# Decoder trunk with experts: new SBUF offsets of the matmul operands, and another order of the weight loads ahead of the routing

## The diff under test

Three things are changed. The persistent tiles are packed to 32 bytes instead of 128, and several of them are placed at chosen offsets modulo 256 bytes: the slots 64 bytes after the place of `x_tok`, `xs_hi` and `xs_lo`, `pick` 64 bytes before it with rows of 1024 bytes, `br_hi` and `br_lo` at it, `pick_t` 64 bytes after `y_hi` and `y_lo`. The shared expert's up weights `shw` move from slot 3 to the second half of slot 1 and are loaded during the last mixer pieces. The expert loads around the routing are reordered: the first half of slot 3 is loaded once the mixer's last remainders are written, its second half after the layer norm, and the second half of slot 1 only after the shared up products.

```diff
--- before.py
+++ after.py
@@ -125,17 +125,18 @@
           sh_w1, sh_w3, sh_w2, ln2_g, ln2_b, out):
     with ExitStack() as ctx:
 
-        place = [(nc.sbuf_base + 127) // 128 * 128]
+        place = [(nc.sbuf_base + 31) // 32 * 32]
 
         def at(name, shape, dt, offset):
             return nc.alloc_sbuf_tensor_at(name, [P] + shape, dt, offset=offset)
 
         def keep(name, shape, dt=F32):
             t = at(name, shape, dt, place[0])
-            place[0] += (int(np.prod(shape)) * 4 + 127) // 128 * 128
+            place[0] += (int(np.prod(shape)) * 4 + 31) // 32 * 32
             return t
 
         x_tok = keep("x_tok", [T, D])
+        X_REST = place[0] % 256
         xs_hi = keep("xs_hi", [KD, S], R32)
         xs_lo = keep("xs_lo", [KD, S], R32)
         tab = keep("tab", [TAB_KEPT])
@@ -152,8 +153,12 @@
         eps = keep("eps", [2])
         rounds_i = keep("rounds_i", [1], I32)
 
+        def skip_to(rest):
+            place[0] += (rest - place[0]) % 256
+
         UNIT = H * S * 4
         slot_at, slots = [], []
+        skip_to(X_REST + 64)
         for i in range(SLOTS):
             slot_at.append(place[0])
             slots.append(keep(f"weights{i}", [2, 2, KD * FE]))
@@ -188,7 +193,7 @@
         wlo = at("wlo", [RING, PB, CW], R32, slot_at[2] + RING * PB * CW * 4)
 
         raw = at("raw", [RING, PB, CW], F32, slot_at[3])
-        shw = at("shw", [2, KD, FE], F32, slot_at[3])
+        shw = at("shw", [2, KD, FE], F32, slot_at[1] + 4 * UNIT)
         lnp1 = at("lnp1", [2, D], F32, slot_at[3] + 4 * UNIT)
         small_w = at("small_w", [3, H, P], F32, slot_at[3] + 4 * UNIT)
         qk = at("qk", [4, 2 * S], F32, slot_at[3] + 6 * UNIT)
@@ -199,6 +204,7 @@
         pool_b = at("pool_b", [H, S], F32, place[0] - UNIT)
         merged = keep("merged", [4, 2 * S])
         one_a2 = at("one_a2", [H, S], F32, place[0] - 2 * UNIT)
+        skip_to(X_REST)
         br_hi = keep("br_hi", [2, KB, S], R32)
         br_lo = keep("br_lo", [2, KB, S], R32)
         tmp1 = keep("tmp1", [2 * S])
@@ -213,7 +219,7 @@
         place[0] = r3
         y2_hi = at("y2_hi", [4, 512], R32, slot_at[0])
         y2_lo = at("y2_lo", [4, 512], R32, slot_at[0] + 2 * UNIT)
-        pick_t2 = at("pick_t2", [2, S], R32, slot_at[0] + 4 * UNIT)
+        pick_t2 = at("pick_t2", [2, S], R32, slot_at[0] + 4 * UNIT + 64)
         xt = at("xt", [KD, S], F32, place[0])
         xg = keep("xg", [KD, QUAD, SPAN])
         y_place = place[0]
@@ -221,8 +227,10 @@
         y_lo = keep("y_lo", [4, 512], R32)
         shared_h = at("shared_h", [2, S], F32, y_place)
         shw2 = at("shw2", [2, D], F32, y_place + 2 * UNIT)
-        pick = keep("pick", [T, QUAD, CAP], R32)
+        skip_to(X_REST - 64)
+        pick = keep("pick", [T, S], R32)[:, :, 0:QUAD * CAP].rearrange("p t (e c) -> p t e c", c=CAP)
         pick_w = keep("pick_w", [T, QUAD, SPAN])
+        skip_to(y_place + 64)
         pick_t = keep("pick_t", [2, S], R32)
         m_sg = keep("m_sg", [2, 2 * P])
         m_t = keep("m_t", [2, 2 * P])
@@ -431,23 +439,25 @@
                 wait_alone(sp, br_ready, l, 6)
                 for v in range(4):
                     gl_pieces(2, 0, v)
-                    if v % 2 == 0:
-                        up_load(1, v // 2, 2)
+                    if v == 0:
+                        up_load(1, 0, 2)
+                    elif v == 2:
+                        for j, w in enumerate((sh_w1, sh_w3)):
+                            sp.dma_start(shw[:, j], w[l].rearrange("(q k) f -> q k f", k=KD)).then_inc(sh_in.sem, 16)
                 for a in range(8):
                     piece(l, w_out[l].rearrange("(k q) c -> q k c", q=P)[:, 2 * (a % 4):2 * (a % 4) + 2, (a // 4) * OW:(a // 4 + 1) * OW],
                           P_OUT + a, rows=wide_rows)
 
                 sp.wait_ge(lo_even.sem, lo_even(l, N_PIECES // 2))
                 sp.wait_ge(lo_odd.sem, lo_odd(l, N_PIECES // 2))
-                for j, w in enumerate((sh_w1, sh_w3)):
-                    sp.dma_start(shw[:, j], w[l].rearrange("(q k) f -> q k f", k=KD)).then_inc(sh_in.sem, 16)
+                up_load(3, 0, QUAD)
                 sp.wait_ge(used.sem, used(l, N_PIECES))
                 sp.dma_start(shw2[:], sh_w2[l].rearrange("(j q) d -> q j d", q=P)).then_inc(sh2_in.sem, 16)
                 down_load(2, 0)
                 sp.wait_ge(ln.sem, ln(l, 12))
+                up_load(3, 1, QUAD)
                 sp.wait_ge(sh_ps.sem, sh_ps(l, 2))
-                up_load(3, 0, QUAD)
-                up_load(3, 1, QUAD)
+                up_load(1, 1, 2)
 
                 def second_and_down(b, r, e):
```

## What the kernel has to compute

```python
for l in range(DEPTH):                       # DEPTH = 2
    m = token_mixer(x, ...)                  # x @ w_in -> retention, pooling, RG-LRU branches
                                             # sum of gates * (branch @ w_branch), then @ w_out
    x = layer_norm(ALPHA * x + m, ln1_g[l], ln1_b[l])
    f = moe_ffn(x, router_w[l], ...)         # 64 experts, 8 per token, and one shared expert
    x = layer_norm(ALPHA * x + f, ln2_g[l], ln2_b[l])

# an expert, or the shared expert:
h = silu(x @ w1) * (x @ w3)                  # w1, w3: 1024 x 256
y = h @ w2                                   # w2: 256 x 1024
```

## Where the time went without the edit

| | |
|---|---|
| median of 3 runs | 1465.45 us (1465.1 to 1467.17) |
| the profiled execution | 1466.98 us, span 1465.2 us |
| granted TensorE clock | 0.997 of full speed |
| TensorE busy | 1442.4 us, 98% |
| VectorE, ScalarE, GpSimd busy | 41%, 29%, 19% |
| DMA | 496.57 MB, 339 GB/s over the span |

### One profiled run, no edit

How to read it: one execution, slowest core, us unless ns; L and a number is a source line. 1 busy time by engine, 2 the same in 40 slices (tenths; PEclk the granted TensorE clock), 3 DMA queues, 4 the chain that set the end, 5 groups by cost and what they waited for, 6 DMA issues and landing times.

```text
span 1465.2 us, 22881 instructions
## 1 busy us (share of the span) xinstructions
PE 1442.4 (98%) x8733; PEld 943.2 (64%) x8733; DVE 593.5 (41%) x973; ACT 418.2 (29%) x614; POOL 275.7 (19%) x214
## 2 busy tenths in 40 slices
PE   9999999999999999999999999999999999999997
PEld 8999998444544454455499999984454445444543
DVE  5867347222232223223358773472222222322234
ACT  4375453111121122112243754531112111211121
POOL 5654442000000000000066544410000000000000
PEclk9999999999999999999999999999999999999999
DMA  8566775899999999999766667668999999999994
GB/s 289 190 208 219 241 238 206 345 405 420 421 422 422 422 422 421 422 422 420 280 220 219 216 199 249 200 255 344 422 421 421 422 422 422 422 422 422 420 421 180
DMA packets 131636, 496.57 MB, mean 339 GB/s; under 512 B 6129, under 2 KB 74986, under 8 KB 81898
## 3 DMA queue, kind: packets, MB, share of 16 engines
q1 hardware_dynamic: 131544, 495.60, 85.9%
q10 hardware_dynamic: 18, 0.01, 0.0%
HBM read 494.53 MB, written 1.05 MB: 338 GB/s over the span
## 4 chain that ended last, share of the span: by engine, by line
PE 84%; issue 7%; POOL 5%; DVE 3%; POOLq 0%; ACT 0%; DVEq 0%
PE bank L781 30%; PE bank L791 15%; PE bank L815 8%; PE bank L763 8%; PE bank L491 6%; PE bank L493 6%; PE bank L492 6%; POOL wlo L343 2%; PE bank L747 1%; PE bank L801 1%; PE bank L806 1%; POOL pooled L1155 1%; POOL lam_t L1112 0%; POOL lam_t L1111 0%; DVE x_tok L1287 0%
## 5 line engine op out<-in xcount | busy, mean ns | idle before, releaser
L781 PE MATMUL bank<-weights,xg 128*64 128x512 f32 x2048 | 445.0, 593 | 0.0
L781 PEld LDWEIGHTS bank<-weights,xg 128*64 128x64 f32 x2048 | 146.9, 137 | 291.5 <-issue 291.2
L791 PE MATMUL bank<-weights,m_ht 128*64 128x512 f32 x1024 | 227.2, 596 | 0.7 <-ACT m_ht L1046 0.7
L491 PE MATMUL bank<-xs_hi,wlo 128*128 128x256 f32 x768 | 219.6, 286 | 8.3 <-DVE wlo L343 4.8
L492 PE MATMUL bank<-xs_lo,whi 128*128 128x256 f32 x768 | 218.2, 284 | 0.0
L493 PE MATMUL bank<-xs_hi,whi 128*128 128x256 f32 x768 | 218.1, 284 | 0.0
L343 POOL TENSOR_TENSOR wlo<-raw,whi 128x1024 fp32r<-128x1024 f32 x70 | 174.8, 2499 | 190.1 <-ACT whi L890 187.0
L890 ACT ACTIVATE whi<-raw 128x1024 fp32r<-128x1024 f32 x144 | 150.5, 1060 | 174.4 <-PE bank L493 135.2
L1189 POOL TENSOR_TENSOR pick_w<-pick,weight 128x224 f32<-128x224 f32 x64 | 34.5, 560 | 848.9 <-PE bank L806 832.2
L1617 DVE TENSOR_TENSOR m_t<-bank,m_sg 128x256 f32<-128x256 f32 x64 | 27.2, 425 | 356.2 <-ACT m_sg L1042 356.2
L1612 DVE SCALAR_TENSOR_TENSOR y_lo<-bank,slot_gate,y_hi 128x512 fp32r<-128x512 f32 x128 | 96.1, 751 | 165.8 <-ACT y_hi L1050 165.8
(11 more groups left out here) (246 smaller groups left out, 1639.9 us busy)
## 6 DMA issues: line engine op xcount, KB each, us to landing
weights<-in_exp_w_dram SPq DMA_DIRECT2D x192, 2048.0 KB, 18.4
raw<-in_w_in_dram SPq DMA_DIRECT2D x104, 512.0 KB, 4.7
raw<-in_w_branch_dram SPq DMA_DIRECT2D x24, 512.0 KB, 4.1
raw<-in_w_out_dram SPq DMA_DIRECT2D x16, 512.0 KB, 3.8
shw<-in_sh_w_dram SPq DMA_DIRECT2D x6, 1024.0 KB, 5.2
lnp<-in_ln_g_dram SPq DMA_DIRECT2D x4, 512.0 KB, 7.6
lnp<-in_ln_b_dram SPq DMA_DIRECT2D x4, 512.0 KB, 9.1
tab<-in_tables_dram SPq DMA_DIRECT2D x2, 766.0 KB, 7.2
```

The source lines that it names most:

```text
L491: nc.tensor.matmul(o, a_lo, b_hi, start=start, stop=False, skip_group_check=True)
L781: mm = nc.tensor.matmul(bank[UP_BANK[X]][64 * e:64 * e + 64, :], xg[:, k, 2 * X + e], slots[n % SLOTS][:, :, e, k * FE:(k + 1) * FE], star ...
L791: mm = nc.tensor.matmul(bank[Y_BANK[i]][64 * e:64 * e + 64, :], m_ht[:, X, j, 64 * e:64 * e + 64], slots[n % SLOTS][:, X, e, j * D + half ...
```

## On the chip

The kernel now needs 0.56% less time.

| | before | after |
|---|---|---|
| median | 1465.45 us (1465.1 to 1470.14, 5 runs) | 1459.0 us (1456.05 to 1459.84, 5 runs) |
| ratio to before, 95% interval | | 0.9944 [0.9927, 0.9961] |
| the profiled execution | 1466.98 us, span 1465.2 | 1459.12 us, span 1457.3 |
| granted clock | 0.997 | 0.997 |

The account below looks back on a forecast made before the run. The prediction took TensorE to bound the kernel, in the experts only just ahead of the DMA. Mixer products (8.3 us) and gathers (5.1 us) gave 13.4 us together, so 1452 us, range 1426 to 1468.

Parts of the forecast that it names:

- TensorE bounds the time: Expert stretches and second half of the mixer: TensorE is busy without a gap and sets the time, in the experts only just.
- A mixer product: Fully busy mixer stretches: about 2,080 products start every 120 ns instead of 107; 4 to 5 ns of each goes, 8.3 us.
- The gathers: Expert steps: 1,024 gathers of 224 columns start every 111.7 ns instead of 94; 4 to 5 ns of each goes, 5.1 us.
- the pace of the up products: Expert up products: 214.5 ns per 512 columns, 0.419 ns a column, taken as the pace mixer products and gathers should reach.
- The loads gain nothing by themselves but make room for faster experts: Loads around the routing: no gain alone, but experts can end up to 7 us earlier per layer, enough for the gathers' 2.6.
- The way to a slower time: DMA writes 64 bytes off run 2% slower, experts end 2 to 3 us later per layer: 1471 us; chance of slower 0.11.

Follow-up runs that it names:

- run 2: Not a run label: these words belong to "DMA writes that run 2% slower", the forecast's way to a slower time.

## Review

### Why the prediction was right in direction and about twice too large

The measured outcome, 1465.45 to 1459.0 us, has one main cause: modulo 128 bytes, the mixer's weight pieces now lie 64 bytes off from the operand that they meet in TensorE. With that one offset alone the kernel took 0.9959 [0.9944, 0.9973] of the time before; with the whole change 0.9944 [0.9927, 0.9961]; with the new load order alone 0.9998 [0.9988, 1.0007]; with every tile moved by 64 bytes and all distances kept 1.0 [0.9991, 1.001].

**TensorE bounds the time: right.** It is busy for 98% of the span before and after. What shortens its products shortens the kernel; loads that come earlier do not: with the new load order alone the kernel took 1466.19 us, against 1467.19 for the kernel before beside it.

**A mixer product (256 columns, started every 120 ns) loses 13 ns, of which a 64-byte distance takes away 4 to 5 ns, 8.3 us in all: right in size.** Over the 3,014 product starts of the mixers that lie 112 to 122 ns after the one before, the mean fell from 119.9 to 116.1 ns, 3.9 ns. That is 11.6 us of product time, of which 9.2 us shows in the stretches ahead of the experts. Part of the rest went into waits: TensorE's waits for `wlo`, the remainders of the weight pieces, rose from 5.3 to 7.7 us. The 192 products of 512 columns at the mixers' ends went the other way, from 227 to 229 ns each. The estimate was close partly by luck: it was argued from the difference between mixer and gather products, and that difference had another cause.

**The gathers (the products with `pick`, 224 columns) lose 18 ns each, and 5 ns of it can be taken away, 5.1 us: wrong; this is the step that failed.** They start every 111.6 ns before and after, and every 111.5 ns with only `pick` and `pick_t` moved. I had charged them for their 224 columns at the pace of the up products, 94 ns, and called the rest loss. But every gather product also loads 128 weight columns. With three of four products cut to 112 columns the pace was still 111.4 ns, so it is not set by the streamed columns, and an offset that eases the stream frees nothing. That the load sets it is argued and not shown, as no run changed the load's width. The Trainium skill, "TensorE: Matmul & The Clock Gate", section "LDWEIGHTS (loading the stationary operand)", puts a weight load at its columns divided by 1.2 per nanosecond, 107 ns for 128. The measured 111.4 ns agree within 5 ns. The up products were the wrong yardstick, for the mixer's 13 ns as for the gathers' 18: they load 64 columns each, and in the trace they start two by two, 6 ns apart, with 423 ns to the next pair, so that 214.5 ns is half of a pair's time and not the time of one product after another.

**The adds, the products with `pick_t` over 512 columns: left out, and they lose.** With `pick_t` 64 bytes off from `y` they start every 232.9 ns instead of 230, one of the experts' steps takes 29.12 instead of 29.07 us, and the experts give back 1.4 us. With the new places of `pick` and `pick_t` alone the kernel took 1.0013 [1.0004, 1.0023] of the time before.

The sum as it came out in the profiled executions: 9.2 us for the mixers, 0 for the gathers, 1.4 back, 7.8 us; the medians differ by 6.4. The forecast was 13.4.

**The loads gain nothing by themselves but make room for faster experts: the first half was right, the second was wrong, and had no effect.** The experts did not become faster, so the room was not needed. And it was not kept: the DMA's pause moved behind the routing, where it moves 143 to 164 GB/s from 255 to 265 us while the next slot is still in use, and the last load again ends about 2 us ahead of its use.

**The way to a slower time, DMA writes that run 2% slower into rows 64 bytes off: did not happen.** No run shows the 2%. The full slices of the expert stretches still move 420 to 423 GB/s.

### What to carry to other kernels

Where TensorE streams one operand of 256 columns and loads 128 weight columns for each product, try distances between the two tiles other than a multiple of 128 bytes, and measure each pair of tiles by itself: here 64 bytes took 3% off the mean pace of the mixer's 256-column products (2 or 6% by stretch), 32 bytes took 1%, and the same 64 bytes cost the 512-column adds 1%. Before a product's overhead is called a loss, set both its streamed columns and its weight columns against rows with the same number of each; the gathers, whose pace did not follow their streamed columns, gained nothing from a new distance.

### What the runs showed of the hardware

- The pace of products that each come with a weight load depends on the relative address of the two operands. With distances that are multiples of 128 bytes the mixer's products were 120 ns apart in the kernel before and in the four variants that kept these distances; at 32 bytes the mean was 118.5 ns, at 64 bytes 116.1 and 116.5. The Trainium skill, "TensorE: Matmul & The Clock Gate", section "Step-by-step: what each phase is for", names two independent read ports of SBUF, one for the streamed operand and one for the weights. Yet here the pace followed the distance between what the two ports read, and not the addresses themselves: 120 ns again with every tile moved by 64 bytes. That it is these two reads that meet, and not one of them and another engine's access, is argued from how steady the pace is; neither this nor where they meet was tested.
- At 64 bytes there are two levels, 113.5 and 118 ns. In the kernel after, 1,156 of the mixers' product starts were 112 to 115 ns after the one before and 1,837 were 117 to 119 ns, and unbroken stretches kept their level: the gate stretch, the last 650 or so products ahead of the 512-column ones, ran at 113.3 ns in the first layer and at 117.8 ns in the second, with the same tiles at the same addresses. That is no rule: with the slots alone moved, the second layer's gate stretch went to and fro without a pause, 113.5 ns with `xs` and 117.6 with `br`. What picks the level stays open. Had all 1,837 starts been at the lower level, that would have been some 8 us of product time, an estimate from the two levels.
- For 512 columns the means are 227 ns in the mixer's last products at multiples of 128 bytes, 229 and 233 ns in the two kernels at 64 bytes, and 234 ns at 32; in the adds they are 228 to 230 ns at multiples of 128 bytes and 233 ns at 64.
- The profiled executions differ by up to 3 us for a reason apart from the addresses. In the kernel before, TensorE waits 2.16 us for `wlo` and begins again at 58.03 us; 0.96 us later the granted clock falls from 2.4 to 1.2 GHz, and the next 17 starts are some 210 ns apart instead of 120, which costs 1.5 us. Windows of the kernel before (window, its length, busy time of PE, PEld, DVE, ACT and POOL, granted clock, DMA share, GB/s):

```profile
55.00:58.00 3.00, 0.87 (x8) 0.67 (x6) 3.00 (x8) 1.06 (x1) 0.61 (x2) 1.00 0.30 105
58.00:60.00 2.00, 1.97 (x12) 1.97 (x13) 1.94 (x3) 0.00 (x0) 2.00 (x1) 0.73 0.26 56
60.00:63.00 3.00, 3.00 (x19) 3.00 (x18) 2.00 (x4) 0.30 (x1) 0.22 (x1) 0.61 0.90 312
```

  The kernel after and the one with the halved gathers have one such stretch, the one with the slots 32 bytes further has two, and the other four profiled executions have none among the mixers' products. So the 9.2 us of the mixers compare like with like.
